# Residual passes inside the layer tail's loop, the SGU gate product on GpSimd, and an earlier load of the spatial weights

### What is the reference?

```python
def sgu_mixer(h, in_w, in_b, ln_g, ln_b, sp_w, sp_b, out_w):
    u, v = jnp.split(jax.nn.gelu(h @ in_w + in_b), 2, axis=-1)
    v = layer_norm(v, ln_g, ln_b).reshape(B, nc, CHUNK, SGU_GROUPS, SGU_GROUP_W)
    mixed = jnp.einsum('gpq,bnqgc->bnpgc', sp_w, v) + sp_b.T[None, None, :, :, None]
    return (u * mixed.reshape(B, T, SGU_WIDTH)) @ out_w
...
    for l in range(DEPTH):
        ...
        xp = layer_norm(ALPHA * xp + mp[2] * op, ln_mix_g[l], ln_mix_b[l])
        fp = expert_choice_moe(modulate(xp, mp[3], mp[4]), router_w[l], moe_w1[l], moe_w3[l], moe_w2[l])
        xp = layer_norm(ALPHA * xp + mp[5] * fp, ln_ffn_g[l], ln_ffn_b[l])
```

### Which lines change?

- Tiles 0 to 7 get their gain and shift passes on DVE inside the tail's loop, at steps 8 to 11 and 14 to 17; the loop behind it keeps tiles 8 to 15.
- The product with `uT` is done by GpSimd; DVE writes the mixed tile and waits, from the third tile on, until GpSimd has used the buffer.
- The spatial weights are loaded after 3 halves in place of 12, then come 7 more paced halves, the load of the output weights, and 8 halves that aren't awaited, one after every second product. Before the barrier 18 halves are issued in place of 21, behind it 7 in place of 4.
- Semaphores of the three kinds of row norm are merged (`row_mean`, `row_sq`, `row_std`, `row_nrm` with running counts), and an unused constant, `onesf`, goes.

```diff
@@ dve_prog
             def sgu_gate(tc):
                 m = mxs[tc % 2]
+                if tc >= 2:
+                    e.wait_ge(sg_out, tc - 1)
                 for g in range(8):
...
                     if g % 4 == 3:
                         ins.then_inc(sx_add, 1)
                     else:
-                        ins.then_inc(dv.sem, dv.up())
-                e.wait_ge(sx_add, 2 * tc + 2)
-                e.wait_ge(dv.sem, dv.n)
-                ug = uT[:, :, tc * 128:(tc + 1) * 128]
-                e.tensor_tensor(out=ug, in0=ug, in1=m.rearrange("p (g q) -> p g q", q=128), op=ALU.mult).then_inc(dv.sem, dv.up())
+                        ins.then_inc(sx_one, 1)
@@ dve_moe, in for t in range(1, NT + 3)
+                if l == 0 and (8 <= t < 12 or 14 <= t < 18):
+                    tc = t - (8 if t < 12 else 10)
+                    xs = xres[:, tc, :]
+                    e.wait_ge(h_tr, 40 + 8 * (tc // 4))
+                    step(e.tensor_tensor(out=xs, in0=xs, in1=flng, op=ALU.mult))
+                    step(e.tensor_tensor(out=xs, in0=xs, in1=flnb, op=ALU.add))
             if l == 0:
-                for tc in range(NT):
+                for tc in range(8, NT):
@@ pool_prog
             pool_moe(e, gp, 0)
-            halve(e, 12, True)
+            halve(e, 3, True)
             e.wait_ge(*wused(pieces[f'w2_0_{NE - 1}_3']))
             e.dma_start(out=spw, in_=spwT_d[:, :].rearrange("p (g q) -> p g q", q=128)).then_inc(spw_ld, 16)
+            halve(e, 7, True)
             issue(e, 'w_out1_1')
-            halve(e, 9, True)
+            for tc in range(NT):
+                ug = uT[:, :, tc * 128:(tc + 1) * 128]
+                e.wait_ge(sx_one, 6 * (tc + 1))
+                e.wait_ge(sx_add, 2 * (tc + 1))
+                e.tensor_tensor(out=ug, in0=ug, in1=mxs[tc % 2].rearrange("p (g q) -> p g q", q=128), op=ALU.mult).then_inc(sg_out, 1)
+                if tc % 2 == 1:
+                    halve(e, 1, False)
             meet(e, 'pool')
```

More of the change, by code:

```diff
@@ L170, in build_program @@
         onesb = A.alloc('onesb', [P, 128], BF16)
-        onesf = A.alloc('onesf', [P, 128], F32)
         iota128 = A.alloc('iota128', [P, 128], BF16)
@@ L509, in build_program @@
         ep_t = [ep_places(0, over(P4)), ep_places(1, Region(nc, P4.base, P4.size))]
-        ep_mm, ep_gm, ep_sum, ep_mean, ep_sq, ep_std, ep_nrm, ep_xn, xm_ok = (
-            sem(f'ep_{k}') for k in ('mm', 'gm', 'sum', 'mean', 'sq', 'std', 'nrm', 'xn', 'xm'))
+        ep_mm, ep_gm, ep_sum, ep_xn, xm_ok = (sem(f'ep_{k}') for k in ('mm', 'gm', 'sum', 'xn', 'xm'))
+        row_mean, row_sq, row_std, row_nrm = (sem(f'row_{k}') for k in ('mean', 'sq', 'std', 'nrm'))
         xres_ld = [sem(f'xres_ld{i}') for i in range(4)]
@@ L558, in act_epilogue @@
                     s = stt_[:, t % 3, :]
[L559 to L562, removed]
+                    e.wait_ge(row_mean, 3 * NT * l + t + 1)
+                    e.activation(out=xsq, in_=xres[:, t, :], func=AF.Square, bias=s[:, 2:3], scale=1.0 / 32, accum_out=s[:, 3:4]).then_inc(row_sq, 1)
+                    e.wait_ge(row_sq, 3 * NT * l + t + 1)
+                    e.activation(out=s[:, 6:7], in_=s[:, 3:4], func=AF.Sqrt, bias=LN_EPS, scale=1.0).then_inc(row_std, 1)
                 if t >= 1 and t - 1 < NT:
@@ L565, in act_epilogue @@
                     s = stt_[:, tc % 3, :]
-                    e.wait_ge(ep_nrm, NT * l + tc + 1)
+                    e.wait_ge(row_nrm, 3 * NT * l + tc + 1)
                     e.activation(out=xres[:, tc, :], in_=xres[:, tc, :], func=AF.Identity, bias=s[:, 5:6], scale=s[:, 4:5]).then_inc(ep_xn, 1)
@@ L602, in dve_epilogue @@
                     e.tensor_scalar(out=s[:, 2:3], in0=s[:, 0:1], scalar1=s[:, 1:2], scalar2=-1.0 / (32 * D), op0=ALU.add,
-                                    op1=ALU.mult).then_inc(ep_mean, 1)
+                                    op1=ALU.mult).then_inc(row_mean, 1)
                 if t >= 1 and t - 1 < NT:
                     s = stt_[:, (t - 1) % 3, :]
-                    e.wait_ge(ep_std, NT * l + t)
+                    e.wait_ge(row_std, 3 * NT * l + t)
                     e.reciprocal(out=s[:, 4:5], in_=s[:, 6:7]).then_inc(dv.sem, dv.up())
                     e.wait_ge(dv.sem, dv.n)
-                    e.tensor_scalar(out=s[:, 5:6], in0=s[:, 2:3], scalar1=s[:, 4:5], scalar2=32.0, op0=ALU.mult, op1=ALU.mult).then_inc(ep_nrm, 1)
+                    e.tensor_scalar(out=s[:, 5:6], in0=s[:, 2:3], scalar1=s[:, 4:5], scalar2=32.0, op0=ALU.mult, op1=ALU.mult).then_inc(row_nrm, 1)
                 if t >= 2:
@@ L659, in build_program @@
         tl_sc = sem('tl_sc')
-        tl_mean, tl_sq, tl_std, tl_nrm, tl_z = (sem(f'tl_{k}') for k in ('mean', 'sq', 'std', 'nrm', 'z'))
+        tl_z = sem('tl_z')
         def moe_at(l):
             return lambda k, n: (msem[k], l * per[k] + n)
-        NCONST = 6 + 45
+        NCONST = 5 + 45
         def pe_prog(e):
@@ L1145, in act_prog @@
                         s = sst[:, tc % 4, :]
-                        e.wait_ge(sv_nrm, tc + 1)
+                        e.wait_ge(row_nrm, 2 * NT + tc + 1)
                         if tc >= 2:
@@ L1152, in act_prog @@
                         s = sst[:, tc % 4, :]
-                        e.wait_ge(sv_mean, tc + 1)
-                        e.activation(out=vsq, in_=vt[tc % 4], func=AF.Square, bias=s[:, 2:3], scale=1.0 / 32, accum_out=s[:, 3:4]).then_inc(sv_sq, 1)
-                        e.wait_ge(sv_sq, tc + 1)
+                        e.wait_ge(row_mean, 2 * NT + tc + 1)
+                        e.activation(out=vsq, in_=vt[tc % 4], func=AF.Square, bias=s[:, 2:3], scale=1.0 / 32, accum_out=s[:, 3:4]).then_inc(row_sq, 1)
+                        e.wait_ge(row_sq, 2 * NT + tc + 1)
                     for tc in (2 * p, 2 * p + 1):
                         s = sst[:, tc % 4, :]
-                        e.activation(out=s[:, 6:7], in_=s[:, 3:4], func=AF.Sqrt, bias=LN_EPS, scale=1.0).then_inc(sv_std, 1)
+                        e.activation(out=s[:, 6:7], in_=s[:, 3:4], func=AF.Sqrt, bias=LN_EPS, scale=1.0).then_inc(row_std, 1)
             meet(e, 'act')
@@ L1191, in spread @@
             def spread(tc):
-                n = NT * l + tc
                 s = fst[:, tc % 6, :]
[L1194 to L1197, removed]
+                e.wait_ge(row_mean, NT + 3 * NT * l + tc + 1)
+                e.activation(out=tsq, in_=xres[:, tc, :], func=AF.Square, bias=s[:, 2:3], scale=1.0 / 32, accum_out=s[:, 3:4]).then_inc(row_sq, 1)
+                e.wait_ge(row_sq, NT + 3 * NT * l + tc + 1)
+                e.activation(out=s[:, 6:7], in_=s[:, 3:4], func=AF.Sqrt, bias=LN_EPS, scale=1.0).then_inc(row_std, 1)
             if l == 1:
@@ L1204, in act_moe @@
                         tc = t - 2
-                        e.wait_ge(tl_nrm, NT + tc + 1)
+                        e.wait_ge(row_nrm, 4 * NT + tc + 1)
                         e.activation(out=xres[:, tc, :], in_=xres[:, tc, :], func=AF.Copy, scale=fst[:, tc % 6, 4:5]).then_inc(tl_sc, 1)
@@ L1407, in dve_prog @@
                         e.wait_ge(sv_gel, tc + 1)
-                        e.tensor_scalar(out=s[:, 2:3], in0=s[:, 0:1], scalar1=-1.0 / (32 * D), scalar2=None, op0=ALU.mult).then_inc(sv_mean, 1)
+                        e.tensor_scalar(out=s[:, 2:3], in0=s[:, 0:1], scalar1=-1.0 / (32 * D), scalar2=None, op0=ALU.mult).then_inc(row_mean, 1)
                 if p >= 2:
@@ L1413, in dve_prog @@
                         s = sst[:, tc % 4, :]
-                        e.wait_ge(sv_std, tc + 1)
+                        e.wait_ge(row_std, 2 * NT + tc + 1)
                         e.reciprocal(out=s[:, 4:5], in_=s[:, 6:7]).then_inc(dv.sem, dv.up())
                         e.wait_ge(dv.sem, dv.n)
-                        e.tensor_scalar(out=s[:, 5:6], in0=s[:, 2:3], scalar1=s[:, 4:5], scalar2=32.0, op0=ALU.mult, op1=ALU.mult).then_inc(sv_nrm, 1)
+                        e.tensor_scalar(out=s[:, 5:6], in0=s[:, 2:3], scalar1=s[:, 4:5], scalar2=32.0, op0=ALU.mult, op1=ALU.mult).then_inc(row_nrm, 1)
             meet(e, 'dve')
@@ L1577, in dve_moe @@
                     e.tensor_scalar(out=s[:, 2:3], in0=s[:, 0:1], scalar1=s[:, 1:2], scalar2=-1.0 / (32 * D), op0=ALU.add,
-                                    op1=ALU.mult).then_inc(tl_mean, 1)
+                                    op1=ALU.mult).then_inc(row_mean, 1)
                 if t >= 3:
@@ L1582, in dve_moe @@
                     xs = xres[:, tc, :]
-                    e.wait_ge(tl_std, NT * l + tc + 1)
+                    e.wait_ge(row_std, NT + 3 * NT * l + tc + 1)
                     e.reciprocal(out=s[:, 4:5], in_=s[:, 6:7]).then_inc(dv.sem, dv.up())
@@ L1586, in dve_moe @@
                         e.wait_ge(dv.sem, dv.n)
-                        e.tensor_scalar(out=s[:, 5:6], in0=s[:, 2:3], scalar1=s[:, 4:5], scalar2=32.0, op0=ALU.mult, op1=ALU.mult).then_inc(tl_nrm, 1)
-                        e.wait_ge(tl_nrm, tc + 1)
```

(14 more changed lines are left out.)

### What did one profiled run look like?

One profiled execution on the slowest core, in us unless ns is written; L12 is line 12 of the kernel. 1 busy time (PEld: TensorE's weight loads), 2 busy tenths in 40 slices (PEclk: granted clock), 3 DMA queues, 4 the chain that ended last, 5 costly groups with the idle time before them and its releaser, 6 DMA issues.

```text
span 3413.6 us, 49661 instructions; the slowest of 8 cores (3373.3 to 3413.6 us)
## 1 busy us (share of the span) xinstructions
PE 2587.9 (76%) x17182; PEld 1606.2 (47%) x17360; DVE 1731.8 (51%) x4372; ACT 820.3 (24%) x1449; POOL 416.9 (12%) x650
## 2 busy tenths in 40 slices
PE   3675656478898888888887856377888998888883
PEld 2252223355565555555553323155555655556550
DVE  0555778644444344333455678654344443444558
ACT  2375645011111111110106555111101111111114
POOL 1400101011111111111000000111111111111004
PEclk9898878699999999999998979599999999999995
DMA  9976949799999999999999976599999999999972
GB/s 193 130 127 90 139 111 170 145 185 189 191 188 192 188 187 175 174 175 174 175 167 113 125 99 116 126 180 188 193 188 192 187 192 191 190 189 186 174 140 99
DMA packets 124060, 557.69 MB, mean 163 GB/s; under 512 B 15414, under 2 KB 53620, under 8 KB 72972
## 3 DMA queue, kind: packets, MB, share of 16 engines
q0 software_dynamic: 106272, 502.96, 87.4%
q1 hardware_dynamic: 17548, 51.54, 4.7%
HBM read 976.58 MB, written 64.02 MB: 305 GB/s over the span
## 4 chain that ended last, share of the span: by engine, by line
DMA 45%; PE 33%; DVE 8%; issue 7%; ACT 4%; POOLq 1%; POOL 1%; DVEq 0%; ACTq 0%; SPq 0%
DMA wslot<-moe_w 37%; PE ps L970 7%; PE ps L919 7%; PE ps L963 6%; PE ps L984 6%; DMA moe_half<-moe_w 3%; PE ps L930 1%; DMA kv_out<-kvst 1%; PE ps L528 1%; DVE hit L1452 1%; DMA wslot<-mod_w 1%; POOLq L326 1%; PE ps L785 1%; ACT sgu_sq L1154 1%; DMA xres<-x_in 1%
## 5 line engine op out<-in xcount | busy, mean ns | idle before, releaser
L970 PE MATMUL ps<-xgT,wslot 128*128 128x256 bf16 x4096 | 581.1, 289 | 252.9 <-DMA wslot<-moe_w 252.8
L1541 DVE TENSOR_TENSOR hid<-silu,ps 128x256 bf16<-128x256 f32 x512 | 215.5, 421 | 934.3 <-ACT silu L1187 928.6
L1187 ACT ACTIVATE silu<-ps 128x256 f32<-128x256 f32 x512 | 196.2, 383 | 1755.5 <-PE ps L970 1755.3
L963 PE MATMUL ps<-xgT,wslot 128*128 128x256 bf16 x4096 | 573.5, 287 | 11.3 <-DVE hid L1541 5.1
L970 PEld LDWEIGHTS ps<-xgT,wslot 128*128 128x128 bf16 x4096 | 417.2, 103 | 343.9 <-issue 276.3
L984 PE MATMUL ps<-wslot,hid 128*128 128x512 bf16 x2032 | 477.7, 379 | 22.4 <-DVE hid L1541 22.4
L1502 DVE SCALAR_TENSOR_TENSOR xres<-xres,ps 128x512 f32<-128x512 f32 x512 | 348.8, 687 | 254.6 <-PE ps L919 253.2
L963 PEld LDWEIGHTS ps<-xgT,wslot 128*128 128x128 bf16 x4096 | 417.9, 103 | 95.5 <-issue 14.8
L919 PE MATMUL ps<-yg,selT 128*128 128x512 bf16 x1808 | 434.4, 379 | 28.3 <-DVE xres L1502 10.5
L291 POOL DMA_DIRECT2D wslot<-moe_w x343 | 185.2, 540 | 1393.5 <-PE ps L984 660.6
L984 PEld LDWEIGHTS ps<-wslot,hid 128*128 128x128 bf16 x2048 | 199.2, 98 | 260.9 <-issue 23.0
(11 more groups left out here) (262 smaller groups left out, 2555.7 us busy)
## 6 DMA issues: line engine op xcount, KB each, us to landing
wslot<-moe_w POOLq DMA_DIRECT2D x343, 1024.0 KB, 36.5
moe_half<-moe_w POOLq DMA_DIRECT2D x41, 1024.0 KB, 19.3
wslot<-moe_half POOLq DMA_DIRECT2D x41, 1024.0 KB, 30.5
wslot<-mod_w POOLq DMA_DIRECT2D x24, 1024.0 KB, 14.4
xst<-x_in SPq DMA_DIRECT2D x4, 2048.0 KB, 13.9
xres<-x_in SPq DMA_DIRECT2D x16, 512.0 KB, 3.7
xm_rows<-xm_tok SPq DMA_DIRECT2D x32, 256.0 KB, 13.1
y<-xres SPq DMA_DIRECT2D x16, 512.0 KB, 2.6
```

The costliest lines, as they stand in the source:

```text
L963: mm = e.matmul(ps[b][:, 0:256], wslot(p1)[:, dc, fc * 128:(fc + 1) * 128], xgT[e_ % 2][:, dc, :], start=dc == 0, stop=dc == KC - 1)
L970: mm = e.matmul(ps[b][:, 256:512], wslot(p3)[:, dc, fc * 128:(fc + 1) * 128], xgT[e_ % 2][:, dc, :], start=dc == 0, stop=dc == KC - 1)
L1187: e.activation(out=s1[fc % 2], in_=ps[4 + fc % 2][:, 0:256], func=AF.Silu).then_inc(msem['silu'], 1)
L1541: e.tensor_tensor(out=hid[fg % 2][:, fc, :], in0=s1[fc % 2], in1=ps[4 + fc % 2][:, 256:512], op=ALU.mult).then_inc(msem['hid'], 1)
```

### How long did it take before?

| | before |
|---|---|
| median of 3 runs | 3418.32 us (3414.88 to 3438.77) |
| the profiled execution's own time | 3415.18 us |
| its span, slowest core | 3413.6 us |
| TensorE busy | 2587.9 us, 76% |
| DVE busy | 1731.8 us, 51% |
| ScalarE busy | 820.3 us, 24% |
| GpSimd busy | 416.9 us, 12% |
| chain that ended last | DMA 45%, PE 33%, DVE 8%, issue 7%, ACT 4% |

### What was predicted before the run?

The prediction took the SGU stage to be bound by a loop through ScalarE and a short piece of DVE. Its terms, -3.9 - 1 + 10 = +5 us, gave 3423 us, with 3406 to 3437 holding 8 times in 10.

### What happened to the run time?

Run time went up by 0.53%.

The changed kernel takes 3436.13 us (median of 15 runs) against 3416.1 us for the kernel before (15 runs): ratio 1.0053, 95% interval 1.0034 to 1.0072, some 18 us slower. The profiled execution took 3434.84 us with a span of 3433.3 us, again on core 4.

What follows compares the result with a forecast made beforehand.

Steps and rivals of the forecast that it cites:

- Residual passes inside the tail's loop: Tail's loop: passes at steps 8 and 9 delay TensorE about 5 us, steps 11 and 15 by 2.6 each; 10 us loss.
- The shorter pass behind the loop: Behind the tail's loop: the pass ended at about 1914 us under TensorE's last projections, so shortening it gives nothing.
- The spatial weights, loaded early: SGU stage start: TensorE's first matmul waits 3.9 us for them; loaded 80 us earlier they cost nothing, 3.9 us gain.
- The products on GpSimd: SGU stage: taking 16 products of 1.23 us from DVE gives next to nothing; about 1 us gain in last four tiles.
- Casts and barrier: Behind the barrier: three more casts, some 10 us each, while queues have room before the expert loop; counted 0.

### Why was the prediction right in direction and short in size?

The main cause of the slower time is the barrier between the SGU stage and the epilogue of layer 1. GpSimd now works and issues loads up to the last moment of the stage, and its drain at the barrier ends only 2.5 to 2.8 us after its last load has landed. No engine computed for 15.9 us there, against 0.4 before (means of eight cores). With the three last casts moved behind the barrier the gap was 5.2 us; with one cast issued at the end of the stage in the kernel before, and nothing else changed, it was 11.3 us and the kernel took 1.0040 times as long. The second, smaller cause is the residual passes inside the tail's loop, 9.3 us, which were forecast.

The forecast was 3423 us, 5 us slower, as the sum of 3.9 and 1 us of gain and 10 us of loss; measured were 3436 us, 18 us slower in ratio. That the range of 3406 to 3437 held it, by 1 us, is luck, for the largest part of the measured loss was counted as nothing. Tail and SGU stage alone, 8.6 us lost and 3.0 won, cost 5.6 us, close to the 5 forecast; misses of single terms cancel in it. By its terms:

- **Residual passes inside the tail's loop delay TensorE by 10 us, through ScalarE's squares and evictions.** Right in mechanism and size. The stretch from the first turn to the first matmul with the spatial weights is 121.2 us with them and 111.9 us with the passes alone taken out, 9.3 us. On the profiled core the first, second and fourth eviction that open a projection came 5.5, 8.2 and 10.8 us late (5, 7.6 and 10.2 forecast), the 2 us by which that core was late already taken off.
- **The shorter pass behind the loop gives nothing.** Right: with all sixteen passes behind the loop TensorE's first matmul with the spatial weights still waited for ScalarE, 0.9 us on every core, and the SGU stage took the same 111.2 us.
- **The spatial weights, loaded early, give 3.9 us.** The wait is gone, but the size was read from one core of one execution. In that trace only cores 4 and 5 waited for the weights, 3.9 and 7.3 us, of which 0.9 stays as a wait for ScalarE: 1.2 us in the mean of eight cores. In the kernel before with one cast issued late, whose tail is the same, seven of eight cores waited for them, 1.1 to 6.4 us, and the mean without the 0.9 is 2.7 us. The term also left something out: in both traces the cores that had waited 3.5 us or longer took 115.3 to 116.2 us for the SGU stage, all others 113.7 or 113.8.
- **The products on GpSimd give next to nothing but 1 us at the end.** The loop over the pairs kept its period of 12.1 us, as forecast. The end gave more: with all products back on DVE the SGU stage took 113.8 us, against 111.0 with them on GpSimd and the casts alike, so the products gave some 2.7 us in place of 1. The product took 2.14 us and not the 2.40 of the nearest row, and runs beside DVE's additions. The small rest of the 3.0 us that the stage gained is that of the spatial weights.
- **Casts and barrier: 0.** This is the step that failed. It counted only what three more casts behind the barrier would cost, and for that nothing was found (epilogue and search 157.3 and 158.6 us, what follows 1207.8 and 1208.8). It left out that other casts moved towards the barrier: the last cast ahead of it went out at the very end of the stage, where before it went out 30 us earlier. It also left out that the last product moved to the engine whose drain is the slowest. Measured: 15.5 us, of which 10.7 go with the three last casts and 4.8 are the drain's own length.

The sum with the measured terms, 8.6 - 3.0 + 15.5 = 21 us (the 8.6 holds the passes and the spatial weights), lies inside the interval of the times (12 to 25 us). What could have told it was in the trace before: a drain of GpSimd of 12.7 us at this barrier, hidden by 18 us of DVE's work that followed it.

Nothing speaks for contention between DVE and GpSimd. DVE's additions took 341 ns with GpSimd's products beside them and 342 without. The Trainium skill, "GPSIMD Engine Reference", section 1, says that GpSimd shares its SBUF interfaces with VectorE and contends with operations that have two SBUF inputs or run in a 2-port mode; the trace agrees as far as it goes, since these additions read one input from PSUM. No operation of DVE on two large SBUF inputs ran beside the products, so that case isn't shown.

### What carries over to other kernels?

Before work or loads are moved to the engine that meets the others at a barrier, look at how long that engine's drain lasts in the trace, and at what hides it: a load issued by GpSimd holds it until 2.5 to 2.8 us after it has landed, and the drain took 4.9 us even with nothing under way. So, as an estimate from these figures, let GpSimd issue its last load the landing time and 3 us ahead of the moment when the others are done, or behind the barrier, and let its last operation end 5 us ahead of it; with the last two products back on DVE and no late load the gap was 0.3 to 0.7 us. Work added to an engine that has idle time in a stage isn't free where another engine's in-order queue stands between it and the next matmul.

### What did the hardware show that was not expected?

- GpSimd's drain took 4.88 us with no load under way and no tensor operation ahead of it in the stage. With a load under way it ended 2.5 to 2.8 us behind its landing. On core 4 that was so in the kernel before, in the same with one cast issued late, and in the changed kernel: drains of 12.7, 13.2 and 16.9 us, landings 10.0, 10.5 and 12.5 us after the issue (the last drain starts 1.9 us before the issue). Where a product of GpSimd runs just ahead, the drain ends 4.9 us behind the product.
- The drains of the other engines at the same barriers are shorter, by the trace before (eight barriers, min/median/max in ns; GpSimd's contain its waits for loads):

```profile
L326 SPq DRAIN  x8: 7/122/131, 3.0 to 2153.7; - x8
L326 POOLq DRAIN  x8: 10548/18767/41395, 9.1 to 2164.3; - x8
L326 PEldq DRAIN  x8: 8/296/690, 12.3 to 2202.7; - x8
L326 ACTq DRAIN  x8: 231/1689/2092, 13.9 to 2153.2; - x8
L326 DVEq DRAIN  x8: 194/828/2404, 14.2 to 2204.2; - x8
```

- GpSimd multiplied 128x1024 elements, bf16 by f32 into bf16, in 2.14 us, and added the same number in f32 in 2.40 us.
